# Within a pair of heads, key products outside the shared PSUM bank are issued first

### Which function is being tuned?

```python
def band_attention(q, k, v, rel, valid, rel_bias):
    bias = rel_bias[:, jnp.clip(rel, -REL_CLIP, REL_CLIP) + REL_CLIP]
    s = jnp.einsum('...qhd,...khd->...hqk', q, k).astype(jnp.float32) * (HEAD_DIM ** -0.5)
    s = s + bias.astype(jnp.float32)
    if valid is not None:
        s = jnp.where(valid, s, -1e30)
    pr = jax.nn.softmax(s, axis=-1).astype(v.dtype)
    return jnp.einsum('...hqk,...khd->...qhd', pr, v)
```

### What was edited?

The key products of a pair are first collected in a list. They are then issued in two passes: those that do not write head 2's part of bank 2, and after them those that do. For the first pair the second pass is empty, so its order stays. The wait on `s_odd` stays ahead of the first product of head 2 into the bank. The bias products keep their order, and no engine's list of units changes.

```diff
                 shares = keys_from(n) < 256
                 last_odd = []
 
+                def pieces(h, a, b):
+
+                    cuts = [a] + [x for x in range(a + 1, b) if (640 * place_in_scores(h) + x) % 512 == 0] + [b]
+                    return zip(cuts, cuts[1:])
+
+                def in_shared_bank(h, a):
+                    return h % 4 == 2 and (640 * place_in_scores(h) + a) // 512 == 2
+
                 def add(p, rows, h, a, b, lhsT, rhs, stop=False):
 
                     at, e = 640 * place_in_scores(h), h % 2
-                    cuts = [a] + [x for x in range(a + 1, b) if (at + x) % 512 == 0] + [b]
-                    for lo, hi in zip(cuts, cuts[1:]):
-                        bank = (at + lo) // 512
-                        if bank == 2 and h % 4 == 2 and shares and last_odd:
-                            last_odd.pop().then_inc(s_odd, 1)
-                            PE.wait_ge(s_odd, 1 + SHARED.index((n, g)))
-                        i = T_.matmul(scores_ps[p:p + rows, at + lo:at + hi], lhsT=lhsT, rhs=rhs(lo, hi), start=(bank, p) not in begun, stop=stop, skip_group_check=True, tile_position=(64 * e, p))
-                        begun.add((bank, p))
-                        if bank == 2 and h % 4 == 1:
-                            last_odd[:] = [i]
+                    bank = (at + a) // 512
+                    if in_shared_bank(h, a) and shares and last_odd:
+                        last_odd.pop().then_inc(s_odd, 1)
+                        PE.wait_ge(s_odd, 1 + SHARED.index((n, g)))
+                    i = T_.matmul(scores_ps[p:p + rows, at + a:at + b], lhsT=lhsT, rhs=rhs, start=(bank, p) not in begun, stop=stop, skip_group_check=True, tile_position=(64 * e, p))
+                    begun.add((bank, p))
+                    if bank == 2 and h % 4 == 1:
+                        last_odd[:] = [i]
                     return i
 
                 for j in (2 * g, 2 * g + 1):
                     Q = QT[:, n % XT, j, :]
                     rows = [slice(64 * e, 64 * e + 64) for e in range(2)]
+                    keys = []
                     if n == SAMPLE:
                         for s in range(4):
                             for e in range(2):
-                                q = Q[rows[e], 32 * s:32 * s + 32]
-                                add(32 * s, 32, 2 * j + e, 0, 512, q, lambda a, b: KC[rows[e], j % 2, 512 * s + a:512 * s + b])
-                                add(32 * s, 32, 2 * j + e, 512 + 32 * s, 544 + 32 * s, q, lambda a, b: KT[rows[e], j, own + a - 512:own + b - 512])
-                        for w in range(2):
-                            for s in range(4):
-                                for e in range(2):
-                                    for a, b, r in ((384, 512, 0), (512 + 32 * s, 544 + 32 * s, 128)):
-                                        i = add(32 * s, 32, 2 * j + e, a, b, pick[rows[e], 32 * s:32 * s + 32], lambda lo, hi: T[rows[e], j, w, r + lo - a:r + hi - a], stop=(w == 1))
+                                keys.append((32 * s, 32, e, 0, 512, KC[rows[e], j % 2, 512 * s:512 * s + 512]))
+                                keys.append((32 * s, 32, e, 512 + 32 * s, 544 + 32 * s, KT[rows[e], j, own + 32 * s:own + 32 * s + 32]))
                     else:
                         for c0, width, r in key_pieces(n):
                             for p, lo, hi in CHUNKS:
                                 a, b = max(c0, lo), min(c0 + width, hi)
                                 for e in range(2):
-                                    add(p, 64, 2 * j + e, a, b, Q[rows[e], p:p + 64], lambda x, y: KT[rows[e], j, r + x - c0:r + y - c0])
-                        for w in range(2):
-                            for p, a, b in ((0, 384, 512), (64, 512, 640), (0, 512, 576), (64, 448, 512)):
-                                for e in range(2):
-                                    if a >= keys_from(n):
-                                        i = add(p, 64, 2 * j + e, a, b, both[rows[e]], lambda x, y: T[rows[e], j, w, x - 384 - p:y - 384 - p], stop=(w == 1))
+                                    keys.append((p, 64, e, a, b, KT[rows[e], j, r + a - c0:r + b - c0]))
+                    for both_rows in (False, True):
+                        for p, count, e, a, b, k in keys:
+                            for lo, hi in pieces(2 * j + e, a, b):
+                                if both_rows == in_shared_bank(2 * j + e, lo):
+                                    add(p, count, 2 * j + e, lo, hi, Q[rows[e], p:p + count], k[:, lo - a:hi - a])
+                    for w in range(2):
+                        if n == SAMPLE:
+                            biases = [(32 * s, 32, a, b, r) for s in range(4) for a, b, r in ((384, 512, 0), (512 + 32 * s, 544 + 32 * s, 128))]
+                        else:
+                            biases = [(p, 64, a, b, a - 384 - p) for p, a, b in ((0, 384, 512), (64, 512, 640), (0, 512, 576), (64, 448, 512)) if a >= keys_from(n)]
+                        for p, count, a, b, r in biases:
+                            for e in range(2):
+                                for lo, hi in pieces(2 * j + e, a, b):
+                                    i = add(p, count, 2 * j + e, lo, hi, pick[rows[e], p:p + 32] if n == SAMPLE else both[rows[e]], T[rows[e], j, w, r + lo - a:r + hi - a], stop=(w == 1))
                 i.then_inc(s_S, 1)
 
             def products(n, g):
```

### Where does the old version spend its time?

One profiled execution on the slowest core, in us unless ns is written; L12 is line 12 of the kernel. 1 busy time (PEld: TensorE's weight loads), 2 busy tenths in 40 slices (PEclk: granted clock), 3 DMA queues, 4 the chain that ended last, 5 costly groups with the idle time before them and its releaser, 6 DMA issues.

```text
span 928.2 us, 34151 instructions; the slowest of 8 cores (915.5 to 928.2 us)
## 1 busy us (share of the span) xinstructions
PE 871.5 (94%) x13000; PEld 632.5 (68%) x13000; DVE 658.9 (71%) x1334; ACT 585.3 (63%) x1177; POOL 249.4 (27%) x434
## 2 busy tenths in 40 slices
PE   4989899999999999999799999999999999999984
PEld 2867657777777776767567767777777767787641
DVE  3579776768777776777567577877777777777744
ACT  4767666576576766657456656667666666775742
POOL 1002143223232334222342223222222222130343
PEclk7999999999999999999899999999999999999997
DMA  8999958668397978589978567645555566777633
GB/s 262 319 305 299 234 103 139 121 135 133 87 158 115 158 141 133 113 121 148 116 135 146 109 119 133 129 85 146 120 108 118 122 142 123 143 159 109 100 59 137
DMA packets 271298, 134.24 MB, mean 145 GB/s; under 512 B 249376, under 2 KB 257824, under 8 KB 267936
## 3 DMA queue, kind: packets, MB, share of 16 engines
q1 hardware_dynamic: 261776, 125.69, 66.1%
q0 software_dynamic: 9360, 6.36, 6.2%
HBM read 57.22 MB, written 19.94 MB: 83 GB/s over the span
## 4 chain that ended last, share of the span: by engine, by line
PE 68%; DMA 9%; DVE 7%; issue 6%; ACT 5%; SPq 2%; POOL 1%; DVEq 0%; ACTq 0%; POOLq 0%
PE bk L452 30%; PE bk L568 11%; PE bk L447 7%; PE scores L482 5%; PE bk L558 5%; PE bk L555 5%; PE bk L535 3%; PE bk L578 3%; DMA PT<-Pe 2%; DMA xr<-xa 2%; DMA xsT<-xsb 2%; ACT xsb L643 2%; DVE nm L901 1%; DVE zas L841 1%; ACT Pe L706 1%
## 5 line engine op out<-in xcount | busy, mean ns | idle before, releaser
L452 PE MATMUL bk<-xsT,Win 128*128 128x128 bf16 x6336 | 382.1, 220 | 13.7 <-DMA xsT<-xsb 5.3
L452 PEld LDWEIGHTS bk<-xsT,Win 128*128 128x128 bf16 x6336 | 365.5, 98 | 38.8 <-issue 18.7
L706 ACT ACTIVATE Pe<-scores,nm 128x640 bf16<-128x640 f32 (+4 forms) x264 | 200.3, 760 | 146.7 <-DVE nm L901 135.0
L901 DVE TENSOR_REDUCE nm<-scores 128x1 f32<-128x640 f32 (+4 forms) x264 | 200.5, 776 | 58.5 <-ACT Pe L706 43.7
L568 PE MATMUL bk<-Wg,late 128*128 128x512 bf16 x528 | 127.2, 387 | 7.0 <-DMA late<-late 6.2
L447 PE MATMUL bk<-Win,xsT 128*128 128x512 bf16 x528 | 125.4, 381 | 0.5 <-DVE u L856 0.5
L1079 POOL TENSOR_TENSOR xr<-xr,gt 128x512 f32<-128x512 f32 x64 | 82.3, 1290 | 114.7 <-DVE gt L957 114.5
L1028 POOL TENSOR_TENSOR st<-st,cst 128x1 f32<-128x1 f32 x98 | 26.4, 269 | 254.3 <-ACT late L712 105.6
L568 PEld LDWEIGHTS bk<-Wg,late 128*128 128x128 bf16 x528 | 49.2, 99 | 62.7 <-issue 12.9
L447 PEld LDWEIGHTS bk<-Win,xsT 128*128 128x128 bf16 x528 | 48.0, 98 | 49.7 <-issue 2.0
L555 PE MATMUL bk<-Wout,yc 128*128 128x512 bf16 x264 | 68.7, 383 | 1.1 <-DVE ca L883 0.9
(11 more groups left out here) (127 smaller groups left out, 1093.3 us busy)
## 6 DMA issues: line engine op xcount, KB each, us to landing
xr<-xa SPq DMA_DIRECT2D x33, 512.0 KB, 4.6
ya<-xr SPq DMA_DIRECT2D x32, 512.0 KB, 3.4
Wg<-wa SPq DMA_DIRECT2D x8, 1024.0 KB, 9.7
Wout<-wa SPq DMA_DIRECT2D x6, 1024.0 KB, 11.0
KC<-wa SPq DMA_DIRECT2D x6, 1024.0 KB, 8.5
VC<-wa SPq DMA_DIRECT2D x5, 1024.0 KB, 10.7
PT<-Pe SPq DMA_TRANSPOSE x132, 3.8
pT<-pa POOLq DMA_DIRECT2D x33, 64.0 KB, 2.9
```

Of the source, the lines that this page charges most:

```text
L452: i = T_.matmul(bank[:, 128 * j:128 * j + 128], lhsT=Win[:, d, f:f + 128], rhs=X[:, d, :], start=(d == 0), stop=(d == 7), skip_group_check ...
L706: S_.activation(out=Pe[:, j % 2, lo // 128:5, e, :], in_=score_rows[:, place_in_scores(h), lo:640].rearrange("p (b k) -> p b k", k=128), f ...
L901: V_.tensor_reduce(out=nm[:, n % 2, h:h + 1], in_=score_rows[:, place_in_scores(h), keys_from(n):640], axis=mybir.AxisListType.X, op=ALU.m ...
```

### What were the times without the change?

| | before |
|---|---|
| median of 3 runs | 924.17 us |
| the profiled execution | 929.27 us, span of its slowest core 928.2 us |
| granted TensorE clock, cores' means | 0.980 to 0.987 |
| TensorE busy | 871.5 us (94%) |
| VectorE busy | 658.9 us (71%) |
| ScalarE busy | 585.3 us (63%) |
| key products `scores<-KT,QT` | 1232 matmuls, 62.3 us |
| bias products `scores<-T,both` | 2016 matmuls, 51.5 us |

### What did the forecast say?

The prediction took the kernel's middle as bound by TensorE, busy 94% of the span. Saving 0.10 us in 60 units gave 6.0 us, 85% counted as 5 us: 919.2 us; it forecast 919.0, 8 in 10 between 914.5 and 923.5.

### What happened to the run time?

New time over old: 0.9958, so close to no change.

The kernel takes 921.71 us with the change against 925.45 us before (medians of 20 runs each, taken in turn). The ratio is 0.9958 with a 95% interval of 0.9938 to 0.9977: faster by 0.42%, or 3.9 us. In some executions the cores of one die have a lower granted clock and take longer, so the ratios and mean spans are of the other executions, and where cores 0 to 3 had a mean granted clock of 0.92 in a whole series, cores 4 to 7 (0.99) alone are compared.

What follows compares the result with a forecast made beforehand.

Steps and rivals of the forecast that it cites:

- the likeliest class, faster by over 0.5%: Whole kernel's time: faster than before by over 0.5%, chance 0.54; within 0.5% had 0.41 and slower 0.05.
- About 0.15 us late, 0.10 us of it to go, 60 units, 6.0 us.: Second pair's second key product: about 0.15 us late at the wait; 0.10 us saved in each of 60 shared-bank units, 6.0 us.
- 0.03 to 0.05 us of the pause to be left.: Second pair's wait: reached after six products at 509.05, semaphore near 509.08, so 0.03 to 0.05 us of the wait remains.
- the loads start in program order: TensorE's weight loads were taken to start in program order, so the wait's cost, about 0.15 us, shows in them.
- I count 85% of it.: Kernel time: 85% of the 6.0 us shows, so 5 us, as TensorE sometimes then waits for something else.
- If row group 1 runs dry, 927 us.: Rival: moved row-group-0 products before bias products idle row group 1 0.15 us a unit, losing 9 us; no separate chance given.

### Why was the prediction right, and where it was not?

The forecast was 919.0 us, 914.5 to 923.5. Measured were 921.71 us, 3.9 us less than before where 5 were forecast, and 0.42% faster. The range held; the likeliest class, faster by over 0.5%, did not come. Of the 2.7 us between forecast and result, 1.3 us is the kernel before, which took 924.17 us in the 3 runs that the forecast started from and 925.45 us in the 20.

**Main cause.** A scores unit computes four heads in two pairs. Head 2's first product into the bank that it shares with head 1 waits until head 1's last product there is released, and while that wait stands, TensorE loads nothing behind it. In a unit with its keys in one piece the release comes 486 ns into the unit. Before the change one product of the second pair had been loaded by then; with it, six have. Such a unit fell from 1171 to 1019 ns. With the new order kept but the wait put back after one product it took 1164 ns; with the old order kept but head 1's products into the bank issued first (release at 317 ns), 1002 ns; with the release 163 ns later, 1333 ns. So the lost time is the release's time less the work allowed ahead of it, and the order as such, with the wait at its old place, is worth 7 ns. In kernel time the change was 3.8 us (error 1.3) ahead of the same order with the early wait, on the four cores that could be compared.

**"About 0.15 us late, 0.10 us of it to go, 60 units, 6.0 us."** The sum was right, 5.8 us over all shared units in the two traces, but by luck: its terms were off and cancel. One unit was read and taken for all. In 18 of 60 the release (395 ns in tile 20) came before the wait stopped anything, and they saved nothing; in 30 the saving was 151 or 152 ns, half as much again as the estimate, and in 8 it was 116. Keys that wrap in the ring are cut into other pieces, which moves the wait.

**"0.03 to 0.05 us of the pause to be left."** This step failed. It put the release near 509.08 us, just ahead of the next load, and the wait behind six products at 0.02 us apiece, at 509.05. In that unit the semaphore rose at 508.99 us, 105 ns before the next load, and with the change the six loads start within 46 ns, the sixth 464 ns into the unit and 23 ns ahead of the release. The pause in the loads is still 126 to 127 ns (172 before), as the release comes at the same 487 ns and the next load at the same 591 ns into the unit. What changed is what ran during it: products of 512, 448, 320 and 384 columns were streaming in their quadrants, where before one of 384 columns was alone in the second pair. The reading took a hole in the weight loads for the loss; the loss was the empty quadrants behind it. Nor do the loads start in program order, as the forecast had it: by the trace's labels, in the unit that it read, one bias product loads at 509.15 us, ahead of three key products at 509.16.

**"I count 85% of it."** This is the share of the units' saving that was to show in the kernel's time. It was 3.9 of 5.8 us, or 67%, and the interval (2.1 to 5.7 us) allows 85%. But the mean spans of the cores show about half in three other runs: 3.0 of 6.5 us (error 0.7) with the release earlier, 4.3 of 7.5 us (0.6) with both measures, and 5.9 us slower for 11.2 us of longer units (0.7) with the release later. So 85% was too high. The table has the mean start of a unit over the cores, against before, beside the sum of the unit savings up to there (us):

```
                    change          new order,       release later
                                    early wait
start of   starts   units      starts   units      starts   units
tile 4      -3.5    -0.2        +0.2    -0.0        +0.3    +0.3
tile 16     -5.4    -2.4        +0.7    -0.5        +4.5    +4.4
tile 17     -7.3    -2.6        -1.1    -0.5        +5.5    +4.9
tile 32     -9.3    -5.8        -1.2    -0.7        +8.5   +10.7
```

The 3.5 us ahead of tile 4 lie in the stage in which weights arrive, where the units account for 0.2 us, and the step of 1.9 us from tile 16 to 17 is in the trace with the early wait too (1.8 us). Neither can be put down to the shorter units. At tile 4 the cores of the trace before differ among themselves by 8 us (120.8 to 128.9 us); a second trace of the change is 2.9 us ahead there too, so where these 3.5 us come from stays open. The timed runs show 3.9 us in all, and the pair of profiled spans (928.2 to 916.3 us, 12 us) overstates that threefold. Between these, 1.9 of 2.2 us show from tile 4 to 16, and 2.0 of 3.2 us from tile 17 to 32. In this last stretch TensorE's idle time, mean of the cores, rose from 6.2 to 7.2 us, which is most of what is missing. The waits of TensorE in it (waiter, releaser: us in total, times, longest), before, core 0 and core 2:

```profile
PE bk L535 <- DVE zas L841: 3.3, 9, 0.5
...
PE bk L535 <- DVE zas L841: 2.9, 8, 0.5
```

and after, core 0 and core 2:

```profile
PE bk L545 <- DVE zas L851: 4.1, 9, 0.6
...
PE bk L545 <- DVE zas L851: 4.3, 9, 0.6
```

and with the release later, core 0:

```profile
PE bk L535 <- DVE zas L841: 0.6, 3, 0.3
```

The value products wait at nine places for VectorE to empty the bank of an earlier projection. TensorE comes to them sooner and stands there longer. As means of the eight cores this wait is 0.8 us with the release later, 3.3 before, 3.2 with the new order and the early wait, 4.2 with the change and with the release earlier, and 4.4 us with both. So it grows as the units get shorter, by 0.9 of the 1.2 us missing with the change, and falls by 2.5 of the 2.8 us missing with the release later (3.0 us later over this stretch for 5.8 us of longer units). That it takes the gain back is read from these traces; no run removed it by itself.

**"If row group 1 runs dry, 927 us."** The rival was that the moved products, all in row group 0 and now together, leave row group 1 without work for 0.15 us a unit. It did not come. The two moved products stand alone at the end of the keys, and the unit is still within 51 ns of one without any pause (1019 against 968 ns with both the new order and the early release).

### What carries over to other kernels?

A wait within one engine's own stream costs the time until its release, less the independent work already handed over; count that work in the columns that stream during the wait, not in the gap between weight loads, and either put long products ahead of the wait or bring the releasing product forward (here 1171 to 1019, to 1002, and with both to 968 ns a unit). Read one unit of every shape that the loop makes before multiplying by their number. Take the gain from unit lengths and from timed runs; the spans of one pair of traces differed by 12 us where the times differed by 4.

### What did the runs show of the hardware?

Matmuls in different quadrants did not start in program order. In a unit with keys in one piece the first pair's key products, by their place in the program, started like this (before, tile 17, core 3, ns from the unit's first load; the ends are modelled):

```
place     1    2    3    4    5    6    7    8
quadrant  0,0  0,0  1,0  1,0  0,64 0,64 1,64 1,64
columns   512  64   256  320  448  128  192  384
start     2    242  9    142  15   229  22   129
end       402  431  302  438  388  445  289  452
release of the seventh: 486
```

The second product, which needs the first one's quadrant, started 113 ns after the eighth. The records name shapes and not places, but all eight shapes differ. "TensorE: Matmul & The Clock Gate" in the Trainium skill (Part 3: Packing small matmuls — row/col tiling) says that matmuls start and end in strict program order; for these starts the trace does not agree, and the measurement decides.

The release did look ordered. The seventh product's modelled end is 289 ns, but its semaphore rose at 486, 41 ns after the last end among the seven up to it (445). With the products into the shared bank issued first it rose at 317, and for the last bias product, with a modelled end of 623, at 649. So from its own modelled end the semaphore rose 197, 45 and 26 ns later, but from the latest modelled end among the products up to it 41, 22 and 25 ns. This fits releases given in program order, as that page of the Trainium skill has the ends; it is an inference from these traces, and no run isolated it. If it holds, an early short product is released late whenever a long chain in another quadrant stands ahead of it, which would be why bringing it to the front worked.

From the rise of the semaphore `s_odd`, for which head 2's first product into the shared bank waits, to the next weight load behind the wait it took 105 ns in the traces before and after alike (486 or 487 to 591 ns, and 649 to 753 with the later release). A release that came at 317 ns, 108 ns before the second pair's first load, cost a pause of 28 ns at most.
